# The output product's terms and the turning of its heads reordered in the last head's stage

## The diff under test

The last two heads of the order of heads are now mLSTM 5 and GDN 5. The heads are turned in six groups (of 4, 4, 4, 2, 1 and 1 head); the first two groups are turned ahead of the last head's levels. All of the last head's 216 projection products come before its levels, where before 52 of them lay inside the levels by the plan's numbers; 48 output products lie in the levels instead, 102 in the recurrence, and 42 after it. Within round 1 the k blocks 0 to 5 of all four column groups come first, then block 6 of each, then block 7 of each. The splits of the output weights are placed anew, on VectorE as single quarters between the recurrence's operations. The rows of the later weight slots are loaded in three pieces where their heads aren't consecutive.

The diff's core:

```diff
@@ -94,12 +94,24 @@
-MIXED = list(range(GH, GH + 4)) + list(range(GH + MH, GH + MH + XH)) + list(range(GH)) + [GH + 4, GH + 5]
-QUADS = len(MIXED) // 4
+MIXED = list(range(GH, GH + 4)) + list(range(GH + MH, GH + MH + XH)) + list(range(GH - 1)) + [GH + 4, GH + 5, GH - 1]
+TURNS = [(0, 4), (4, 8), (8, 12), (12, 14), (14, 15), (15, 16)]
 UNITS_OF = {GATE: 2, KV: 2, GK: 4, GQ: 2, MK: NC, OWNP: 1, WOUT: 1}
 PRODUCTS_OF = {GATE: 2 * KT}
 TICKS = {GATE: 2, KV: 1, GK: 2, GQ: 1, MK: 1, OWNP: 1}
-LOADS = {KV: 1, GATE: 2, GK: 2, GQ: 1, MK: 2, OWNP: 1, WOUT: 2}
+LOADS = {KV: 1, GATE: 2, GK: 2, GQ: 1, MK: 2, OWNP: 1}
+def out_runs(r):
+    heads = MIXED[r * KT:(r + 1) * KT]
+    starts = [0] + [j for j in range(1, KT) if heads[j] != heads[j - 1] + 1]
+    return [(a, b, heads[a]) for a, b in zip(starts, starts[1:] + [KT])]
+def loads_of(kind, n):
+    return len(out_runs(n // GROUPS)) if kind == WOUT else LOADS[kind]
...
@@ -133,14 +145,14 @@
         early = [i for i in fit if ends[i] <= needed]
-        last = early[-1] if early else fit[0] if fit else final
+        last = len(UNITS) - 5 + 2 * (s - FIRST_OUT) if s > FIRST_OUT else early[-1] if early else fit[0] if fit else final
         out.setdefault(last, []).append(s)
     return out
 def loaded(slot):
-    return 16 * sum(LOADS[SLOTS[s][0]] for s in range(slot % RING, slot + 1, RING))
+    return 16 * sum(loads_of(*SLOTS[s]) for s in range(slot % RING, slot + 1, RING))
...
@@ -180,6 +192,9 @@
+FILL_LAST = dict([("vt", 20), ("d0", 50), ("d1", 62), ("d2", 84)])
 def ends_of(p):
...
@@ -457,7 +472,7 @@
-        T_BANK = [4, 5, 5, 4]
+        T_BANK = [2, 3, 5, 5, 5, 3]
...
@@ -583,10 +596,12 @@
+            for s in range(FIRST_OUT + RING, FIRST_OUT + RING + 2):
+                load(s)
             sp.wait_ge(S["g_c"], (ABOVE + 1) * GH)
             sp.dma_start(x_own[:, :], x[OWN * P:SEQ, :]).then_inc(S["o_loaded"], 16)
             sp.dma_start(fg_row[:, :], final_g.partition_broadcast(P)).then_inc(S["o_loaded"], 16)
-            for s in range(FIRST_OUT + RING, len(SLOTS)):
+            for s in range(FIRST_OUT + RING + 2, len(SLOTS)):
                 load(s)
...
@@ -966,14 +987,15 @@
                     z_gate(h)
-                    for q in range(QUADS - 1):
-                        turned_hi(q)
+                    split_hi(LATE)
+                    turned_hi(2)
+                    split_hi(LATE + 1)
                     m_first(h)
-                    split_hi(LATE - 1)
+                    turned_hi(3)
+                    split_hi(LATE + 2)
                     m_carried(h)
+                    split_hi(LATE + 3)
                     m_square(h)
-                    split_hi(LATE)
-                    split_hi(LATE + 1)
                 if h + 1 < GH:
...
@@ -995,9 +1017,8 @@
                 gdn(h)
-            split_hi(LATE + 2)
-            turned_hi(QUADS - 1)
-            split_hi(LATE + 3)
+            turned_hi(4)
+            turned_hi(5)
             for i, (first, last) in enumerate(OUT_PARTS):
...
@@ -1034,6 +1055,13 @@
                 lo_quarters(QUARTERS * (s + 1))
+            OUT_SPLIT = (LATE, LATE, LATE + 1, LATE + 2, LATE + 2, LATE + 3, LATE + 4, LATE + 4)
+            def out_quarter(h, c):
+                if h == GH - 1:
+                    lo_quarters(QUARTERS * OUT_SPLIT[c], 1)
...
@@ -1373,9 +1400,15 @@
                 spare(cum, "vt", "d1", 4 * (h % 2))
+                if h == GH - 1:
+                    dve.wait_ge(S["x_silu"], 1)
+                    ox_z = own[:, O_XZ:O_XZ + XW]
+                    dve.tensor_tensor(ox_z, ox_z, own[:, O_XQ:O_XQ + XW], ALU.mult).then_inc(S["mixed"], 1)
                 inverted(h)
                 next_keys(h)
                 spare(cum, "d1", "d2", 0)
+                if h == GH - 1:
+                    split_lo(FIRST_OUT)
                 masked_back(h)
...
@@ -1398,25 +1431,18 @@
-                if c == 0:
-                    split_lo(FIRST_OUT)
-                    turned_lo(0)
                 if c == 1:
                     m_start(MH - 1)
-                    turned_lo(1)
-                if c == 2:
-                    split_lo(FIRST_OUT + 1)
                     turned_lo(2)
                 if c == 3:
                     m_pairs(MH - 1)
-                    split_lo(FIRST_OUT + 2)
+                    turned_lo(3)
                 if c == 5:
                     m_gate(MH - 1)
-                    split_lo(LATE - 1)
                 if c == 6:
                     m_mean(MH - 1)
                 if c == 7:
-                    split_lo(LATE)
+                    m_norm(MH - 1)
...
@@ -1494,6 +1520,7 @@
                     spare(cum, past, f"y{c}", 1)
+                    out_quarter(h, c)
                     if c:
...
@@ -1526,11 +1555,10 @@
             finish_a(GH - 1)
-            m_norm(MH - 1)
             finish_b(GH - 1)
-            split_lo(LATE + 1)
-            turned_lo(QUADS - 1)
             split_lo(LATE + 3)
+            turned_lo(4)
+            turned_lo(5)
             dve.wait_ge(S["o_loaded"], 32)
...
@@ -1800,9 +1828,11 @@
-                if q == QUADS - 1:
+                if q in (3, 4):
+                    pe.wait_ge(S["t_lo"], q)
+                if q == 5:
                     pe.wait_ge(S["g_done"], GH)
-                for k in range(4 * q, 4 * q + 4):
+                for k in range(*TURNS[q]):
                     head = MIXED[k]
...
@@ -1819,47 +1849,56 @@
                 if c == 0:
-                    turn(0)
-                if c == 1:
-                    turn(1)
+                    turn(2)
                 if c == 2:
-                    pe.wait_ge(S["t_lo"], 2)
                     m_turn(MH - 1)
-                    turn(2)
+                    turn(3)
                 if c == 3:
                     m_pairs(MH - 1)
                 if c == 4:
                     m_out(MH - 1)
-            out_order = ([(0, i, j) for i in range(GROUPS) for j in range(UNIT)]
-                         + [(1, i, j) for i in range(GROUPS) for j in range(UNIT)])
-            OUT_STEPS = [f"{s}{c}" for c in range(2, NC) for s in ("r", "y", "s")]
+            def turned_in(r, k):
+                return next(q for q, (a, b) in enumerate(TURNS) if a <= r * KT + k < b)
+            out_order = ([(0, i, k, term) for i in range(GROUPS) for k in range(KT) for term in range(TERMS)]
+                         + [(1, i, k, term) for first, last in ((0, 6), (6, 7), (7, 8)) for i in range(GROUPS)
+                            for k in range(first, last) for term in range(TERMS)])
+            LEVEL_STEPS = [f"{s}{l}" for l in range(BLOCK_LEVEL, LEVELS) for s in ("b", "t")]
+            CHAIN_STEPS = [f"{s}{c}" for c in range(NC) for s in ("r", "y", "s")]
+            IN_LEVELS = 2 * UNIT
+            IN_CHAIN = 2 * UNIT + 3 * 6 * TERMS
             def output(upto):
                 while st["out"] < upto:
-                    r, i, j = out_order[st["out"]]
-                    k, term = divmod(j, TERMS)
+                    r, i, k, term = out_order[st["out"]]
                     s = FIRST_OUT + GROUPS * r + i
                     wh, wl = weights(s)
-                    if j in (0, UNIT // 2):
-                        pe.wait_ge(w_split, s + 1)
-                        pe.wait_ge(S["t_lo"], 2 * r + j // (UNIT // 2) + 1)
-                        pe.wait_ge(S["unit_out"], ALL_UNITS)
+                    if term == 0:
+                        if k in (0, 6, 7):
+                            pe.wait_ge(w_split, s + 1)
+                        if r == 0 and k == 0:
+                            pe.wait_ge(S["unit_out"], ALL_UNITS)
+                            pe.wait_ge(S["m_state"], MH)
+                        if k in (0, 4, 6, 7):
+                            pe.wait_ge(S["t_lo"], turned_in(r, k) + 1)
+                    last = k == KT - 1 and term == TERMS - 1
                     mm = pe.matmul(out_part(i), (mx_hi, mx_hi, mx_lo)[term][:, r * KT + k, :],
-                                   (wh, wl, wh)[term][:, k, :], start=(r == 0 and i != 1 and j == 0),
-                                   stop=(r == 1 and i != 0 and j == UNIT - 1), skip_group_check=True)
-                    if j == UNIT - 1:
+                                   (wh, wl, wh)[term][:, k, :], start=(r == 0 and i != 1 and k == 0 and term == 0),
+                                   stop=(r == 1 and i != 0 and last), skip_group_check=True)
+                    if last:
                         mm.then_inc(S["unit_done"], 1)
                     st["out"] += 1
             def fill(h, step, cum):
-                if h < GH - 1:
-                    project(cum[step][0])
-                elif step in OUT_STEPS:
-                    output(GROUPS * UNIT * (OUT_STEPS.index(step) + 1) // len(OUT_STEPS))
+                project(cum[step][0])
+                if h == GH - 1 and step in LEVEL_STEPS:
+                    output(IN_LEVELS * (LEVEL_STEPS.index(step) + 1) // len(LEVEL_STEPS))
+                elif h == GH - 1:
```

(52 more changed lines are left out.)

## The computation

```python
proj = rms_norm(x, norm_g) @ w_in                       # 1024 tokens, 1024 -> 8216 columns
o_gdn = rms_norm(gated_delta_rule(...)) * silu(g_z)     # 6 heads of 128
h_ml  = rms_norm(mlstm(...) * sigmoid(m_o)) * silu(m_z) # 6 heads of 128
o_mem = softmax(x_q @ mem_k.T * SCALE) @ mem_v * silu(x_z)   # 4 heads of 128
mixed = concatenate([o_gdn, h_ml, o_mem], axis=-1)      # 16 heads of 128 = 2048
out = rms_norm(x + mixed @ w_out) * final_norm_g        # w_out: 2048 x 1024
```

## The kernel as it stood

| | before |
|---|---|
| median of 3 runs | 622.19 us (621.93 to 624.06) |
| profiled execution | 621.8 us, span of its slowest core 620.1 us |
| spans of the eight cores | 611.8 to 620.1 us |
| PE busy, share of the span | 564.9 us, 91% |
| DVE busy | 390.9 us, 63% |
| ACT busy | 310.9 us, 50% |
| DMA, mean | 88 GB/s |

### Its profile

How to read it: one execution, slowest core, us unless ns; L and a number is a source line. 1 busy time by engine, 2 the same in 40 slices (tenths; PEclk the granted TensorE clock), 3 DMA queues, 4 the chain that set the end, 5 groups by cost and what they waited for, 6 DMA issues and landing times.

```text
span 620.1 us, 12322 instructions; the slowest of 8 cores (611.8 to 620.1 us)
## 1 busy us (share of the span) xinstructions
PE 564.9 (91%) x5075; PEld 512.8 (83%) x5075; DVE 390.9 (63%) x967; ACT 310.9 (50%) x644; POOL 44.3 (7%) x75
## 2 busy tenths in 40 slices
PE   7669989969999999999989999999999999987856
PEld 4447789858999889998889988899888998976856
DVE  5566498534635878537945577655698547675583
ACT  5547654325448166561744816367265572552541
POOL 6121000000001000110001100010000100000000
PEclk9978999979999999999989999999999999989999
DMA  6832044730510435200250043310434202404440
GB/s 177 252 123 69 1 145 136 199 82 1 166 41 1 140 83 137 69 1 6 80 137 2 2 137 85 108 30 2 137 81 142 69 2 69 145 11 137 137 134 35
DMA packets 75514, 54.43 MB, mean 88 GB/s; under 512 B 16497, under 2 KB 73664, under 8 KB 75458
## 3 DMA queue, kind: packets, MB, share of 16 engines
q1 hardware_dynamic: 75458, 53.64, 30.2%
HBM read 52.32 MB, written 1.31 MB: 86 GB/s over the span
## 4 chain that ended last, share of the span: by engine, by line
PE 68%; DVE 16%; issue 5%; DMA 4%; ACT 4%; SPq 2%; POOL 0%; DVEq 0%; POOLq 0%
PE ps L1555 23%; PE ps L1561 23%; DVE w_lo L1030 5%; PE ps L1983 2%; ACT w_hi L724 2%; DMA x_in<-in_x 2%; PE ps L1712 2%; PE ps L1850 2%; PE ps L1990 2%; DVE block_step L1323 2%; DVE b_inv L1326 1%; PE ps L1576 1%; PE ps L1910 1%; DMA cut<-by_rows 1%; PE ps L1952 1%
## 5 line engine op out<-in xcount | busy, mean ns | idle before, releaser
L1561 PE MATMUL ps<-w_hi,xn_hi 128*128 128x256 f32 x512 | 152.5, 298 | 0.0
L1561 PE MATMUL ps<-w_lo,xn_hi 128*128 128x256 f32 x512 | 149.0, 291 | 0.0
L1561 PE MATMUL ps<-w_hi,xn_lo 128*128 128x256 f32 x512 | 148.4, 290 | 0.0
L1030 DVE TENSOR_TENSOR w_lo<-w_raw,w_hi 128x512 fp32r<-128x512 f32 x172 | 110.4, 684 | 7.0 <-ACT w_hi L724 6.5
L1555 PE MATMUL ps<-xn_hi,w_hi 128*128 128x512 f32 (+1 forms) x240 | 92.7, 386 | 11.7 <-DVE w_lo L1030 11.7
L1561 PEld LDWEIGHTS ps<-w_hi,xn_hi 128*128 128x128 f32 x512 | 98.0, 191 | 0.8 <-DVE w_lo L1030 0.2
L1561 PEld LDWEIGHTS ps<-w_lo,xn_hi 128*128 128x128 f32 x512 | 98.3, 192 | 0.3
L1561 PEld LDWEIGHTS ps<-w_hi,xn_lo 128*128 128x128 f32 x512 | 97.8, 191 | 0.6
L1555 PE MATMUL ps<-xn_hi,w_lo 128*128 128x512 f32 (+1 forms) x240 | 91.6, 382 | 0.0
L1555 PE MATMUL ps<-xn_lo,w_hi 128*128 128x512 f32 (+1 forms) x240 | 91.3, 380 | 0.0
L724 ACT ACTIVATE w_hi<-w_raw 128x2048 fp32r<-128x2048 f32 (+1 forms) x44 | 81.9, 1874 | 0.0
(11 more groups left out here) (328 smaller groups left out, 1063.5 us busy)
## 6 DMA issues: line engine op xcount, KB each, us to landing
w_raw<-in_w_in SPq DMA_DIRECT2D x19, 1024.0 KB, 5.6
w_raw<-in_w_in SPq DMA_DIRECT2D x24, 512.0 KB, 5.2
x_in<-in_x SPq DMA_DIRECT2D x8, 512.0 KB, 6.3
w_raw<-in_w_mem_kv SPq DMA_DIRECT2D x4, 1024.0 KB, 7.0
w_raw<-in_w_out SPq DMA_DIRECT2D x8, 512.0 KB, 4.9
w_raw<-in_w_out SPq DMA_DIRECT2D x4, 768.0 KB, 4.6
x_in<-in_mem SPq DMA_DIRECT2D x2, 512.0 KB, 6.0
w_raw<-in_w_out SPq DMA_DIRECT2D x4, 256.0 KB, 5.1
```

What stands on the lines that cost most here:

```text
L1030: ins = dve.tensor_tensor(low, w_raw[at], w_hi[at].bitcast(F32), ALU.subtract)
L1561: return pe.matmul(dst, (xh, xh, xl)[term][:, k, :], (wh, wl, wh)[term][:, k, :], start=(j == 0), stop=(j == UNIT - 1))
```

## Timing with the edit

New time over old: 0.9899, so faster.

The changed kernel takes 615.58 us (median of 6 runs, 615.16 to 619.70), the kernel before 622.08 us beside it: ratio 0.9899, 95% interval 0.9871 to 0.9927. It is 6.5 us faster.

The account below looks back on a forecast made before the run. The last head's chain of small matmuls and VectorE steps, with what follows its recurrence, bounds the end. Behind the recurrence -10.5, ahead of the levels +6.3, waits -4 sum to -8.2 us: 614.0 us, range 609.5 to 618.5.

Parts of the forecast that it names:

- Behind the recurrence the change removes most: After the last head's recurrence: 13.8 us from turn to last product become about 3.3, a gain near 10.5 us.
- 13.8 us from turn to last product: Old end: last four heads turned at 599.16, round-1 products still running at 612.54.
- The 3.3 us for the new end: One head left behind the recurrence: transpose 0.3 us, two copies 1 us, 12 products 2.5 us at 0.22 us each.
- The 30 other products fit under the last head's normalisation.: Behind the recurrence: the output products beside the last head's 12 hide under its normalisation.
- The levels begin some 6.3 us later.: Ahead of the levels: 52 projection products add 6.3 us, turning eight heads 1.5 us; 1.57 us falls into idle time.
- Turning eight heads there: Ahead of the last head's levels: turning eight heads costs 1.5 us more.
- The price of 0.12 us a product: Projection products moved ahead of the levels: 0.12 us each, from some 82 starts between 602.52 and 612.54.
- Single quarters should give back about 4 us: In the recurrence: low parts split as single quarters, not batches of four, recover about 4 of 7.2 us of waits.
- the 7.2 us of waits that the forecast counted: TensorE's waits put down to batches of four splits: 4.6 us for low parts, 2.6 us behind them for rhs.

## Afterwards

### Why the prediction came out as it did

The forecast was 614.0 us, 8.2 us faster; measured were 615.58 us, 6.5 us faster. The largest term came out nearly right, two were mis-sized, one rested in the main on a wrong cause, and one effect was left out. That the total came so near is in part luck, since the errors offset each other.

**Main cause.** The whole gain lies in the last head's stage, which holds the same output products before and after. From its entry to the last product it took 90.5 us on the slowest core, now 83.1. Two things carry it, and they overlap.

First, TensorE no longer falls to 1.2 GHz. Before, it was granted that clock for 10.2 us of the stage (median of eight cores), early in the recurrence, whose chunks 0 and 1 had no products, and behind the copies of the four last heads, on some cores also in the levels and later chunks; now for none on seven of eight cores. A spell costs 1.0 to 1.5 us: the recurrence of the kernel before took 28.83 us with one spell and 30.3 with two, and with its splits as quarters 28.80 us with none and 29.80 with one. The slowest core had three spells, in the levels, in the recurrence and behind the normalisation, and lost them: at these prices an estimate of 3 to 4.5 of the 7.4 us, so about half. No run of the changed kernel takes the clock back alone.

Second, of 84 products and the turn of four heads that stood behind the last head's normalisation, 12 products and one head are left. That stretch fell from 15.1 us to 5.0, for 7.7 us more ahead of the levels: a net of 2.4, of which 1 us or more is the third of those spells. Putting the last four heads back into one group brought the stretch back to 11.5 us, with low clock on all eight cores, and the time to 619.7 us. Another 1.3 us came from the normalisation, ahead of which no whole slot of low parts stands on VectorE any more.

The condition for all of it is that VectorE's low parts of five slots fit into the recurrence one quarter at a time: with them in batches the kernel took 621.4 us and nothing was gained.

**"Behind the recurrence the change removes most", 10.5 us.** Right in cause and nearly in size: 10.1 us from the head's norm to the last product. The parts missed and offset each other. The old end was put at 13.8 us from turn to last product, and is 14.7: the last product starts at 613.84, not near 612.54. The 3.3 us for the new end are too many (2.6, at full clock, where the forecast took the low one), and its own terms, 0.3, 1 and 2.5 us, add up to 3.8. Against that, two things were missed. The turn now comes 2.4 us after the head's norm instead of 0.4. And all column groups now finish within the last 12 products, so their final additions queue behind them: the finish is 6.9 us instead of 6.2, and 6.3 again where the last 24 products stand together.

**"The 30 other products fit under the last head's normalisation."** Wrong for 12 of them. The 18 ahead of mLSTM 5's turn fit; that turn, its copies and 12 products last until 603.99, and GDN 5 was ready at 601.95. With both heads turned together the stretch from norm to last product took 5.1 us instead of 5.0 and the time was the same within the noise (614.9 us): the separate group is worth nothing that shows.

**"The levels begin some 6.3 us later."** Mis-sized: 7.7 us on the slowest cores, 8.0 in the medians. The 52 products were counted (53 by the trace), not what stands between them: the small matmuls of the mLSTM head whose products they are (about 0.6 us), its last output matmuls, moved ahead of the levels (0.5 us), and a wait of 0.8 us for an evacuation. Turning eight heads there took 0.8 us where 1.5 were put down. The price of 0.12 us a product is right at full clock, though the forecast misread its source: between 602.52 and 612.54 start 73 products, not 82, the first fourteen of them 0.21 us apart.

**"Single quarters should give back about 4 us" of the recurrence's waits.** This step failed for the recurrence. Of the 7.2 us of waits that the forecast counted, 1.9 lie in the normalisation behind it. TensorE's waits in the recurrence fell from 6.2 to 4.4 us and its length by 1.9 us on the slowest core, more than half of which is the clock: at full clock the kernel before would have taken 27.4 to 27.8 us by estimate, against 27.0 now. Splitting by quarters alone, in the kernel before, took the wait for low parts away but raised those for rhs, the operand that VectorE makes for the y product of each chunk, from 2.6 to 6.0 us; the recurrence took 28.8 us at full clock and the kernel 624.4 us. Only the normalisation shortened there, from 4.26 to 3.06 us. So quarters gave nothing in the recurrence, where they also brought low-part work that the batch had done behind it (4.4 us of VectorE in place of 2.9); they shorten the normalisation. In the changed kernel they let the recurrence take in 12.5 us of that work, and it loses nothing by it. Why so much more is free there, when 1.5 us more cost time in the kernel before, stays open.

**Left out: the clock.** The traces had it, 0.91, 0.94 and 0.89 in the stage's windows, but the sum used it only for the twelve products of the new end, where it no longer holds, and not for levels and recurrence. By stages of the slowest core the forecast promised too much in the recurrence and the normalisation together (4 us; measured 1.9 and 1.3), ahead of the levels (1.4 us), behind the norm (0.4) and at the finish (0.6), and too little in the levels, for which it had nothing and which gave 1.9 us and had one of the spells before.

The Trainium skill, page "TensorE: Matmul & The Clock Gate", section "What's actually happening", says that the array has two clocks, 1.2 and 2.4 GHz, that the lower one is the default, and that activity releases it to the higher. The traces agree: product starts lie 0.12 and 0.21 to 0.22 us apart, and 54 products fewer brought the clock down for half of the recurrence.

### What to carry to other kernels

Where a chain of small dependent matmuls sets the pace, independent products between its steps do two things: they use the waits, and they keep TensorE at its full clock, which the chain's own matmuls need as well. Read the granted clock by stage before costing such a change, and take what lies behind the chain (copies of several tiles, whole slots of splits) apart until only the last tile's work is left there. What another engine must add for it has to come in small pieces; in the changed kernel 19 pieces of 0.7 us left the recurrence at 27.0 us, and batches of 2.5 us took the whole gain back. Such pieces aren't free in every place: in the kernel before, two slots cut into them made the recurrence 1.0 to 1.4 us longer, by an estimate for equal clock.

### What the runs showed of the hardware

- Leaving out 54 of 94 products made the recurrence 2.2 us longer (27.0 to 29.2 us); about half of it was granted 1.2 GHz, where the changed kernel had full clock on seven of eight cores.
- The low clock came without a long pause: on the slowest core of the kernel before it fell at 571.55, and from the recurrence's start at 565.65 until then TensorE was busy for 2.8 of 5.9 us, with 2.2 us as its longest wait.
- 24 products put into the empty chunks 0 and 1 took the low clock away there on all eight cores.
- Products of 256 columns start 0.12 us apart at full clock and 0.21 us apart at the low one. The Trainium skill, page "TensorE: Matmul & The Clock Gate", section "Wait — 56ns, not 53.3ns?", gives the columns divided by 2.4 GHz plus about 2.5 ns, from which 0.109 us would be an estimate. The twelve products of the new end, and the old end's products once full clock is back, show 0.12, and the measurement decides.
